# Modulation weights loaded and summed in 512-column halves instead of 256-row blocks, with the side loads released at the first used chunk

### Which function is being tuned?

```python
def ada_modulation(cond, w, b):
    m = (cond @ w + b)[:, None, :]
    return jnp.split(m, 6, axis=-1)

def modulate(h, shift, scale):
    return h * (1.0 + scale) + shift

sh1, sc1, g1, sh2, sc2, g2 = ada_modulation(cond, w_mod[l], b_mod[l])
out, ... = token_mixer(modulate(rmsnorm(x, norm1_g[l]), sh1, sc1), ...)
x = x + g1 * out
x = x + g2 * routed_moe(modulate(rmsnorm(x, norm2_g[l]), sh2, sc2), ...)
```

### What was edited?

A w_mod chunk becomes 512 rows x 512 columns (still 1 MB, now in pieces of 2 KB per row rather than 4 KB); two such chunks make one half row, and `mod_sums(n)` now sums one half in one bank, so it is called for each of the twelve halves. The copy of a half waits for its own two chunks. For the second modulation row the first half's copy and transposes come before the second half's. In the mixer `mod_sums(5)` moves behind the recurrence's output matmuls; the other odd halves follow the even ones directly. The side loads on GpSimd's queue wait for the first used chunk rather than for the eighth landed one. The amount of weights, matmuls and copies is the same.

```diff
             def load_mod(m):
                 nonlocal n
-                for r in range(4):
-                    load(n, ring[:, n % RING, :].rearrange("p (k n) -> p k n", k=2),
-                         w_mod[0, 256 * r:256 * (r + 1), m * D:(m + 1) * D].rearrange("(k p) n -> p k n", p=P))
-                    n += 1
+                for half in range(2):
+                    for r in range(2):
+                        src = w_mod[0, 512 * r:512 * (r + 1), m * D + 512 * half:m * D + 512 * (half + 1)]
+                        load(n, ring[:, n % RING, :].rearrange("p (k n) -> p k n", k=4),
+                             src.rearrange("(k p) n -> p k n", p=P))
+                        n += 1
...
-            pool.wait_ge(slot_loaded[mod_at(2) + 3], 16)
+            pool.wait_ge(chunks_used, 1)
             small_load("masks_loaded", k_pool, const_masks)
...
             def mod_part(n):
-                dve.wait_ge(chunks_used, mod_at(n - n % 2) + 4)
+                dve.wait_ge(chunks_used, mod_at(n) + 2)
...
+            mod_part(2)
             for t in range(2):
                 V.scalar_tensor_tensor(rows[:, t, :], xres[:, t, :], rstd[:, t:t + 1], gsc, ALU.mult, ALU.mult).then_inc(ev("rows_scaled"), 1)
-            mod_part(2)
+            dve.wait_ge(ev("rows_scaled"), 2)
             mod_part(3)
-            dve.wait_ge(ev("rows_scaled"), 2)
             add_shift(2)
             add_shift(3)
...
             def mod_sums(n):
-                if n == 2:
-                    pe.wait_ge(ev("mod_part"), 2)
-                elif n == 8:
-                    pe.wait_ge(ev("mod_out"), 6)
+                if n in (2, 3):
+                    pe.wait_ge(ev("mod_part"), n - 1)
+                elif n in (8, 9):
+                    pe.wait_ge(ev("mod_out"), n - 3)
                 at = mod_at(n)
-                for r in range(4):
+                for r in range(2):
                     slot_wait(at + r)
-                    w = ring[:, (at + r) % RING, :].rearrange("p (k n) -> p k n", k=2)
-                    for kk in range(2):
-                        for half in range(2):
-                            j = (2 * r + 2 * half + kk) % 4
-                            ins = mm(B[mod_bank(n + half)][32 * j:32 * (j + 1), :], condT[:, 2 * r + kk, :],
-                                     w[:, kk, 512 * half:512 * (half + 1)], start=r < 2, stop=r >= 2, tile_position=(0, 32 * j))
+                    w = ring[:, (at + r) % RING, :].rearrange("p (k n) -> p k n", k=4)
+                    for j in range(4):
+                        ins = mm(B[mod_bank(n)][32 * j:32 * (j + 1), :], condT[:, 4 * r + j, :], w[:, j, :],
+                                 start=r == 0, stop=r == 1, tile_position=(0, 32 * j))
                     ins.then_inc(chunks_used, 1)
...
             mod_sums(0)
+            mod_sums(1)
             mod_spread(0)
             mod_spread(1)
             mod_sums(2)
             mod_spread(2)
+            mod_sums(3)
+            h_transpose(0)
             mod_spread(3)
-            h_transpose(0)
             h_transpose(1)
...
             ins.then_inc(ev("o_ps"), 1)
+            mod_sums(5)
             pe.wait_ge(ev("kst_ready"), 1)
...
             mod_sums(6)
+            mod_sums(7)
...
             mod_sums(8)
+            mod_sums(9)
...
             mod_sums(10)
+            mod_sums(11)
```

### Where does the old version spend its time?

How to read it: one execution, slowest core, us unless ns; L and a number is a source line. 1 busy time by engine, 2 the same in 40 slices (tenths; PEclk the granted TensorE clock), 3 DMA queues, 4 the chain that set the end, 5 groups by cost and what they waited for, 6 DMA issues and landing times.

```text
span 1199.3 us, 14044 instructions
## 1 busy us (share of the span) xinstructions
PE 1104.8 (92%) x5486; PEld 479.1 (40%) x5486; DVE 237.1 (20%) x472; ACT 164.3 (14%) x289; POOL 19.9 (2%) x39
## 2 busy tenths in 40 slices
PE   6899999999999989898989898989898989898985
PEld 2688955544343423242323242323242323242322
DVE  2335761520101111111111111111111111111112
ACT  1222340211010101010101010101010101010102
POOL 0400000000000000000000000000000000000000
PEclk9899999999999999999999999999999999999998
DMA  9995378579999999999999999999999999999992
GB/s 321 336 360 219 114 256 323 211 292 422 422 422 422 422 422 421 422 421 422 421 422 422 422 422 422 422 422 422 422 422 422 422 422 422 422 422 422 422 422 99
DMA packets 79881, 455.36 MB, mean 380 GB/s; under 512 B 7983, under 2 KB 21315, under 8 KB 30582
## 3 DMA queue, kind: packets, MB, share of 16 engines
q1 hardware_dynamic: 76784, 446.73, 91.6%
q0 software_dynamic: 2080, 6.98, 1.7%
q10 hardware_dynamic: 998, 1.39, 0.5%
HBM read 453.36 MB, written 1.70 MB: 379 GB/s over the span
## 4 chain that ended last, share of the span: by engine, by line
DMA 56%; PE 25%; DVE 2%; SPq 2%; issue 1%; ACT 1%; DVEq 0%
DMA ring<-in_w_up 56%; PE bank L1465 16%; PE bank L1335 2%; SPq L366 2%; PE bank L1427 2%; PE bank L1476 1%; PE bank L1133 1%; PE bank L1450 1%; ACT k_pool L631 0%; PE bank L1140 0%; PE bank L1405 0%; PE bank L1369 0%; DVE xres L941 0%; DVE xres L1092 0%; ACT colsT L617 0%
## 5 line engine op out<-in xcount | busy, mean ns | idle before, releaser
L1465 PE MATMUL bank<-ring,colsT 128*64 128x512 f32 x2048 | 466.7, 598 | 47.1 <-DMA ring<-in_w_up 32.9
L1465 PEld LDWEIGHTS bank<-ring,colsT 128*64 128x64 f32 x2048 | 136.5, 137 | 373.4 <-issue 226.8
L1465 PE MATMUL bank<-ring,k_pool 128*64 128x512 f32 x1024 | 226.8, 595 | 14.9 <-ACT k_pool L631 14.9
L1465 PEld LDWEIGHTS bank<-ring,k_pool 128*64 128x64 f32 x1024 | 70.7, 137 | 149.7 <-issue 127.9
L1014 DVE TENSOR_SCALAR k_pool<-bank 128x512 f32<-128x512 f32 x32 | 22.1, 692 | 539.7 <-PE bank L1465 539.7
L1427 PEld LDWEIGHTS bank<-keyT,rows 128*128 128x128 f32 x544 | 66.7, 196 | 26.2 <-issue 25.1
L1427 PE MATMUL bank<-keyT,rows 128*128 128x128 f32 x544 | 73.2, 288 | 0.3 <-ACT colsT L617 0.3
L1018 DVE TENSOR_SCALAR k_pool<-bank 128x512 f32<-128x512 f32 x32 | 22.1, 691 | 233.9 <-PE bank L1465 233.9
L1476 PE MATMUL bank<-d_pool,colsT 64*128 64x512 f32 x264 | 65.6, 615 | 0.0
L627 ACT ACTIVATE k_pool<-k_pool 128x512 f32<-128x512 f32 x32 | 20.2, 630 | 243.9 <-DVE k_pool L1014 243.9
L1181 PE MATMUL bank<-colsT,ring 128*128 128x256 f32 x224 | 49.6, 380 | 1.1 <-DVE colsT L729 0.8
(11 more groups left out here) (295 smaller groups left out, 531.4 us busy)
## 6 DMA issues: line engine op xcount, KB each, us to landing
ring<-in_w_gate SPq DMA_DIRECT2D x128, 1024.0 KB, 24.4
ring<-in_w_up SPq DMA_DIRECT2D x128, 1024.0 KB, 26.3
ring<-in_w_down SPq DMA_DIRECT2D x128, 1024.0 KB, 24.4
ring<-in_w_mod SPq DMA_DIRECT2D x24, 1024.0 KB, 11.3
ring<-in_w_in SPq DMA_DIRECT2D x13, 1024.0 KB, 12.7
ring<-in_w_out SPq DMA_DIRECT2D x4, 1024.0 KB, 6.3
k_pool<-in_const_masks POOLq DMA_DIRECT2D x1, 1024.0 KB, 8.0
g<-in_b_mod POOLq DMA_DIRECT2D x2, 512.0 KB, 11.6
```

The costliest lines, as they stand in the source:

```text
L1465: ins = mm(bank[CAP * half:CAP * (half + 1), :], lhsT(2 * r + kk), w[:, kk, 512 * half:512 * (half + 1)], start=m == 2 and r == 0 and kk = ...
```

### How long did it take before?

| what | value |
|---|---|
| time, median of 3 (range) | 1201.17 us (1200.05 to 1205.84) |
| the profiled execution | 1201.17 us, its span 1199.3 us |
| TensorE busy | 1104.8 us (92%) |
| the chain that ended last | DMA 56%, PE 25%, DVE 2%, SyncE's queue 2% |
| DMA rate with the experts' loads (from 250 us on) | 421 to 422 GB/s |
| DMA rate, 235 to 245 us (ring full) | 0 GB/s |
| first matmul of the first expert | 245.4 us |
| DMA rate with w_mod, 20 to 32 us | mostly 400 to 424 GB/s |
| DMA rate with w_in alone, 60 to 80 us | about 348 GB/s |
| GpSimd's queue (q0), 0 to 60 us | 1408 packets, 4.89 MB |
| TensorE's granted clock, 20 to 30, 30 to 40, 40 to 50 us | 1.00, 0.66, 1.00 of full speed |

### What did the forecast say?

The prediction took the start to be bound by TensorE waiting for w_mod, the mixer by TensorE itself. It summed 9 + 1 - 2.5 - 2 = +5.5 us to 1206.5 us, range 1201 to 1211.

### What happened to the run time?

The kernel now needs 0.95% more time.

| kernel | median us (range) | ratio to the kernel before, 95% interval |
|---|---|---|
| before | 1204.59 (1200.05 to 1205.84) | 1 |
| changed | 1215.39 (1214.53 to 1216.14) | 1.0095 (1.0073 to 1.0118) |

The change makes the kernel slower by 0.95%, some 11 us: the medians lie 10.8 us apart, the ratio answers to 11.4. The two profiled executions lie a little further apart, with spans of 1199.3 and 1212.0 us.

A forecast was written before the change was run, and what follows sets the result against it.

The forecast's parts named there:

- the tail behind the last modulation chunk: Start, last w_mod sums to first projection: only one half's copy, broadcast, adds and transposes remain of 7.3 us, about 2.5 less.
- the early side loads: Start: nearly all 3.8 MB of side loads slip in ahead of the last w_mod chunk, 9 us at 400 GB/s.
- The first expert decides, and the start passes through: Before the first expert at 245.4 us the ring is full; whatever shifts that matmul shifts the end by the same amount.
- Turns by packet: DMA at the start: two loaded queues take turns packet by packet, 277 against 284, though the side packets are larger.
- Pieces of 2 KB: w_mod loads: 2 KB instead of 4 KB pieces run between 348 and 415 GB/s, adding 1 us.
- TensorE gains nothing from earlier side loads: Start: TensorE's projections hardly wait for data, so releasing the side loads earlier gains it nothing.
- The mixer: Mixer: waits of 0.97 and 1.10 us ahead of the broadcast and fourth sums mostly go, about 2 us back.

### Why the change made the kernel slower, and why the prediction was right in direction and short in size

The prediction was slower by 5.5 us (1206.5 us, 1201 to 1211); the kernel became slower by 0.95%, about 11.4 us, to 1215.39 us, which is above the range. The direction and the main cause were right. Of the 8.9 us between the two times 3.4 are the starting point: 5.5 us were added to a median of three of 1201.17 us, and the median of five for the kernel before is 1204.59. The rest is in the sum. Two of its steps failed: the tail behind the last modulation chunk, forecast 2.5 us shorter, was 0.4 longer, and the early side loads, taken as 9 us, cost 11.25.

**The main cause.** The changed kernel lets GpSimd's side loads go when the first chunk of the modulation weights is used (at 21.9 us) rather than when the eighth has landed, and they push in ahead of the chunks that the first projection waits for. Shown by taking it away and by doing it alone: the changed kernel with only that wait put back takes 1201.4 us (ratio 0.9984 to the kernel before, against 1.0095), and the kernel before with only that wait changed takes 1212.09 us (ratio 1.0056, 1.0041 to 1.0072). The side loads themselves are needed by nothing that early: the first of them to be read, the masks, is read at 57.2 us, behind the start of the first projection.

**The first expert decides, and the start passes through.** Right. The ring is full before the first expert and the experts stream at 422 GB/s, so a shift of the first expert by 12.8 us made the span 12.7 us longer.

**Turns by packet.** Right. From 28 to 32 us the side queue moved 269 packets and 0.96 MB, the ring's queue 269 packets and 0.54 MB. With 4 KB pieces of w_mod it was 195 and 192 packets, and the ring got 0.73 MB. The page "DMA: Bandwidth & Descriptors" of the Trainium skill, section "Queues, rings and completion order", says that each DMA engine takes turns between its queues packet by packet; the equal counts agree. The page puts some 9 to 17 descriptors into a packet. A packet of this profile is one row piece (0.54 MB in 269 is 2.0 KB each), and from 27.0 to 27.5 us the 16 engines together moved 16 of one queue and 18 of the other, so a turn here was nearer one piece than many. The smaller piece therefore lowers what the ring gets for a turn, which is the one way seen in which the new chunk shape makes the side loads dearer: the last sums were 11.25 us late with 2 KB pieces and 9.95 with 4 KB. That difference is not much above the 0.7 us by which such an interval varied between two traces with the same loads.

**The price of the early side loads: taken as 9 us, measured 11.25.** The step divided 3.84 MB by 400 GB/s. While the small side loads were in the queue the whole DMA moved less: 222 GB/s from 32 to 36 us and 296 from 36 to 40, at a busy share of 1.01 to 1.08. With only the 1.58 MB of large ones (masks, keys and two more) released early the last sums came 2.9 us later; the remaining 2.26 MB cost the other 8.4. A second part is that the chunk counts as landed only when its last piece has: by 44 us the ring's queue had moved 8.51 MB, more than the 8.39 MB of the eight w_mod chunks (1.05 MB each), and from 40 to 44 us its 312 packets had 1.4 KB each on average, so about half were already w_in's pieces of 1 KB, yet the last w_mod sums could not begin before 45.9. The same page, section "Why a DMA increments its semaphore by 16 and not by 1", says that the engines of one transfer finish independently and each adds to the semaphore; the stretch agrees with that. How the 2.25 us split between the two parts was not measured. The step was also off in its start, without harm: it had the side loads issued at 19 us and moving from 23.5, with 3.3 MB of w_mod to come. They were issued at 21.9 and moved from 26, with 2.0 MB to come (8.39 less 6.43), and still 3.27 of their 3.84 MB had moved by 42 us.

**Pieces of 2 KB: taken as 1 us, measured 0.7 to 1.4.** With the side loads late the last sums came 15.03 and, in a second trace with the same loads, 14.32 us behind the first ones, against 13.64 before, at 384 to 387 GB/s instead of 395 to 412.

**The tail behind the last chunk: forecast 2.5 us shorter, measured 0.4 longer.** This is the step that failed outright. The prediction said that only one half's copy, broadcast, adds and transposes would remain. The diff already shows that it isn't so: on VectorE the copy of the second half, which waits for the last chunk, stands ahead of the adds of the first half, and on TensorE the first half's transposes, which need those adds, stand ahead of the second half's broadcast. The changed kernel's timeline has them one after the other: copy of the second half at 47.9 us, the first half's adds at 48.6, its transposes at 49.3, the second half's broadcast at 51.1. Moving the first adds ahead of the copy shortened this tail by 1.6 us, with late side loads (7.46 to 5.82 us) and with early ones (9.71 to 8.11, which is 1.2 under the 9.30 of the kernel before).

The clock sets the length of this tail too, but it is no part of the miss, as it was low in both kernels: at 0.50, the 1.2 GHz level, from 32 to 38 us in the kernel before and from 32 to 52 in the changed one. At that level the old order took 9.30 us, and 9.83 with only the side loads' wait changed; the new order took 9.71. With the clock at 1.00 the new order took 7.46 us with late side loads, and 7.47 with early ones and filler matmuls in the waits. So the low clock costs the new order 2.2 us, and the 1.8 us by which the tail with late side loads is shorter than before compare a fast clock with a slow one and cannot be put down to the halves. No run has the old order at the full clock.

**A cost left out: the clock in the first projection, 1.7 us.** It was at 1.00 in the kernel before and at 0.59 from 56 to 60 us in the changed one, so the first projection took 8.9 us instead of 7.2. With fillers it took 7.2 again. It also took 7.2 in the kernel before with only the wait changed (52.63 to 59.84), though its last sums ran at 0.50 as well; so the late data alone do not bring this cost.

**"TensorE gains nothing from earlier side loads".** Right as long as w_mod is the limit, too strong as a rule. The fifth projection waited 0.28 us for w_in in the kernel before, 1.56 with the changed order and late side loads, 2.91 when the tail was cut by a further 1.6 us, and not at all where side loads came early. In the third case the time stayed where it was (1202.21 against 1201.4 us): behind the last w_mod chunk the arrival of the fifth w_in chunk is the next limit, and late side loads share the engines with it.

**The mixer: forecast 2 us back, measured about 2.5.** From the first output matmul of the recurrence to the first residual product it is 57.75 us before and 55.18 in the changed kernel. The waits of 0.97 us ahead of a broadcast and of 1.10 us ahead of the fourth sums are gone from the chain, as the prediction had it. The granted clock dips for some microseconds in this stretch in most runs, and each number holds such a dip: the new order took 53.55 us in two traces at the full clock and 59.8 in two with the clock at 0.50 to 0.56 for some 12 us. An estimate takes the dips out. In the two traces of the old order (57.75 and 59.26 us) the slow matmuls took 1.7 and 3.2 us longer than the same ones at full clock, which leaves 56.05 us in both against 53.55, so 2.5 us.

By these terms, forecast 9 + 1 - 2.5 - 2 = +5.5; measured 11.25 + 1.4 + 0.4 - 1.7 = +11.35, where the last term is the rest up to the first expert, the mixer's gain less the first projection's clock and small differences between. Half of the missing 5.9 us is the tail (2.9), then come the side loads' price (2.25) and smaller parts. All these terms are read from single traces.

**What stays open.** In the traces the early release moved the first projection by 10.5 us with the old chunk shape and by 13.5 with the new one. Timed, it cost 13 us with the new shape, and with the old one 6.8 us by the ratio and 8.8 by the medians. The executions of one kernel differ by as much as that gap (1208.7 to 1214.3 us with the old shape and the early release, 1200.6 to 1208.4 for the kernel before in the same rounds). One thing that differs between traces is the clock's dip in the mixer, where the new order's stretch ran from 53.55 to 59.8 us; what decides its length was not looked into.

### What carries over to other kernels?

A transfer that nobody waits for is not free when it shares the DMA engines with one that sets the start: release it behind the last critical chunk, and expect a share by number of packets, so that the queue with the smaller pieces loses. When work is cut in halves to shorten a tail, read both engines' program orders to the end: one instruction of the late half ahead of one of the early half puts both back in a row. A wait for data on TensorE can be paid twice, once as the wait and once as the slow clock in the work behind it; compare two tails only at the same granted clock, or the clock's 2 us pass for an effect of the order.

### What did the runs show of the hardware?

- Two DMA queues with work moved equal numbers of packets, 269 and 269 with 8 KB and smaller side packets against 2 KB ones, 195 and 192 against 4 KB ones.
- The DMA engines were fully busy at 222 GB/s (busy share 1.08) with small and mid-sized pieces of two queues in turn, and at 422 GB/s with the experts' loads; the busy share alone told nothing of this.
- TensorE's granted clock went from 1.00 to 0.50 in or right behind waits for w_mod that lasted 1.6 us in the kernel before, 2.3 in the changed one and up to 5.7 in the others. In the changed kernel it was 0.50 through the sparse work up to 52 us, 1.00 from 53 to 55.6, and 0.50 again through about 3 us of dense matmuls, until 59.2; those took up to 634 ns where the median is 379.
